# A tile's small batch of transposes first, and its copy ahead of the convolution, in the projections of a Mamba-2 layer

**Profile.** The page is one execution under the profiler, slowest core; times in us unless marked ns, Lnnn a source line. Parts: engine busy times, 40 slices in busy tenths (PEclk is TensorE's granted clock), DMA queues, the critical chain, the costliest instruction groups (busy, mean ns, idle before and its releaser), DMA issues.

```text
span 2925.9 us, 45972 instructions; the slowest of 8 cores (2910.7 to 2925.9 us)
## 1 busy us (share of the span) xinstructions
PE 2521.5 (86%) x17006; PEld 1350.7 (46%) x17006; DVE 1177.9 (40%) x1716; ACT 1048.9 (36%) x1437; POOL 408.8 (14%) x542
## 2 busy tenths in 40 slices
PE   1877888888999979799997778888889998879998
PEld 1444444444455534355553444444445554335554
DVE  0455288852431041432035544887443203133302
ACT  2645455540421041522044455555332203143201
POOL 1000444301011000011100014442001110000000
PEclk9899999998999999999999999999999999989999
DMA  9222311117466430266732223111136654013332
GB/s 197 41 37 45 71 52 62 55 45 124 76 118 118 88 90 4 46 118 116 152 76 40 37 44 91 59 55 48 40 56 118 118 110 104 1 29 57 60 62 90
DMA packets 69046, 215.96 MB, mean 74 GB/s; under 512 B 7776, under 2 KB 10208, under 8 KB 68832
## 3 DMA queue, kind: packets, MB, share of 16 engines
q0 software_dynamic: 42912, 151.28, 30.1%
q1 hardware_dynamic: 25920, 61.74, 6.1%
HBM read 332.78 MB, written 31.46 MB: 124 GB/s over the span
## 4 chain that ended last, share of the span: by engine, by line
PE 74%; issue 8%; DVE 8%; ACT 6%; DMA 3%; DVEq 0%; ACTq 0%; POOL 0%; SPq 0%; POOLq 0%
PE pa L443 69%; PE pm L443 6%; DVE arena L1231 4%; DVE arena L1228 2%; ACT arena L915 2%; ACT arena L1164 2%; ACT arena L942 1%; DMA arena<-ada_w 1%; DMA arena<-ssd_w_out 1%; DVE arena L1308 1%; DMA arena<-xT 1%; ACT arena L924 1%; DVE arena L1469 0%; ACT arena L934 0%; ACT arena L931 0%
## 5 line engine op out<-in xcount | busy, mean ns | idle before, releaser
L443 PE MATMUL pa<-arena 128*128 128x512 bf16 (+4 forms) x14354 | 2339.7, 322 | 151.0 <-DVE arena L1231 93.7
L443 PEld LDWEIGHTS pa<-arena 128*128 128x128 bf16 (+2 forms) x14354 | 1231.6, 100 | 1225.2 <-issue 379.1
L1231 DVE TENSOR_TENSOR arena<-arena 128x512 bf16<-128x512 bf16 (+5 forms) x568 | 415.6, 741 | 517.4 <-ACT arena L971 373.4
L1228 DVE SCALAR_TENSOR_TENSOR arena<-pa,arena 128x1279 f32<-128x1279 f32 (+3 forms) x164 | 203.6, 1256 | 635.2 <-PE pa L443 481.2
L443 PE MATMUL pm<-arena 128*128 128x2 bf16 (+3 forms) x2652 | 249.6, 218 | 242.7 <-ACT arena L915 113.5
L924 ACT ACTIVATE arena<-arena 128x1280 bf16<-128x1280 f32 (+1 forms) x90 | 95.0, 1055 | 662.0 <-DVE arena L1228 653.2
L971 ACT ACTIVATE arena<-pa 128x1280 f32<-128x1280 f32 x128 | 158.1, 1238 | 395.1 <-PE pa L443 395.1
L443 PEld LDWEIGHTS pm<-arena 128*128 128x128 bf16 x2652 | 130.4, 98 | 339.1 <-issue 304.4
L1164 ACT ACTIVATE arena<-pa 128x512 bf16<-128x512 f32 x320 | 191.1, 599 | 247.8 <-PE pa L443 232.6
L1231 DVE TENSOR_TENSOR arena<-pa,arena 128x512 bf16<-128x512 f32 (+3 forms) x308 | 196.8, 639 | 125.1 <-PE pa L443 124.7
L1228 DVE SCALAR_TENSOR_TENSOR arena<-arena 128x512 f32<-128x512 f32 (+4 forms) x294 | 183.6, 688 | 124.2 <-ACT arena L934 55.7
(11 more groups left out here) (42 smaller groups left out, 328.1 us busy)
## 6 DMA issues: line engine op xcount, KB each, us to landing
arena<-mlp_w POOLq DMA_DIRECT2D x128, 512.0 KB, 8.3
arena<-ada_w POOLq DMA_DIRECT2D x96, 512.0 KB, 6.8
st_out<-arena SPq DMA_DIRECT2D x80, 256.0 KB, 2.1
arena<-ssd_w_in POOLq DMA_DIRECT2D x32, 512.0 KB, 5.2
arena<-xT SPq DMA_DIRECT2D x16, 640.0 KB, 7.2
arena<-ssd_w_out POOLq DMA_DIRECT2D x16, 512.0 KB, 11.5
arena<-dftA SPq DMA_DIRECT2D x16, 512.0 KB, 8.6
x_spill<-arena SPq DMA_DIRECT2D x8, 640.0 KB, 8.3
```

Of the source, the lines that this page charges most:

```text
L443: return pe.matmul(out, lhsT, rhs, start=start, stop=stop, skip_group_check=True)
L1228: return dve.scalar_tensor_tensor(out=out, in0=in0, scalar=scalar, in1=in1, op0=op0, op1=op1)
L1231: return dve.tensor_tensor(out=out, in0=in0, in1=in1, op=op)
```

**Old kernel.**

| what | value |
|---|---|
| time, median (lowest to highest of 3) | 2925.69 us (2924.61 to 3062.9) |
| profiled execution: its own time | 2927.76 us |
| profiled execution: span of the slowest core (core 1) | 2925.9 us |
| TensorE busy (matmul) | 2521.5 us, 86% |
| VectorE / ScalarE / GpSimd busy | 1177.9 / 1048.9 / 408.8 us |
| 206.6 to 299.1 us (tiles 11 to 23 of layer 0), 92.53 us: TensorE, VectorE, ScalarE busy | 69.19, 48.98, 47.28 us |
| the same stretch: granted clock of TensorE, share of the DMA engines | 0.98, 0.28 |

**Computes.**

```python
def ssd_mixer(h, n_seg, h0_f, h0_b, w_in, conv_w, conv_b, ...):
    proj = h @ w_in
    z = proj[..., :D_INNER]
    xbc = proj[..., D_INNER:D_INNER + D_XBC]          # 3072 channels: x, B, C
    ...
    xbc = jax.nn.silu(centred_dwconv(xbc, conv_w, conv_b, n_seg))   # 3 taps along the tokens
    xs, Bm, Cm = ...                                   # split of xbc
    y_f, hf = ssd_scan(xs, dt[:, :, 0], A[0], Bm, Cm, h0_f)
    y_b, hb = ssd_scan(flip(xs), flip(dt[:, :, 1]), A[1], flip(Bm), flip(Cm), h0_b)
    y = y_f + flip(y_b) + d_skip[:, None] * xs
    y = y.reshape(b, L, D_INNER) * jax.nn.silu(z)
    return rmsnorm(y, norm_w) @ w_out, hf, hb
```

**Patch.** The small batch of a tile (blocks 8 and 9) is transposed first, into `PM[0]`; then the first large batch into `PM[1]`, and the second into `PM[0]`, which waits for VectorE's copy of the small one. VectorE makes that copy for tile t - 2 ahead of `conv(t)`, where it stood behind it. The projection that reuses a `PA` buffer waits for the last of VectorE's instructions that reads it ("n"), where it waited for the two small edge additions behind that as well. The other lines follow the new numbering of the semaphores.

```diff
@@ z (TensorE)
-                        pe.wait_ge(S["cvv"], at("cvv", j, 22 + zt - 6, "last"))
+                        pe.wait_ge(S["cvv"], at("cvv", j, 22 + zt - 6, "n"))
@@ project (TensorE)
-                        pe.wait_ge(S["cvv"], at("cvv", j, t - 2, "last"))
+                        pe.wait_ge(S["cvv"], at("cvv", j, t - 2, "n"))
@@ pm_free, to_tm (TensorE)
-                def pm_free(u):
-
-                    if u >= 2:
-                        n = "tm" if (u - 2) % 3 == 2 else "tma"
-                        pe.wait_ge(S[n], at(n, j, (u - 2) // 3, (u - 2) % 3))
+                def pm_free(t, b):
+
+                    if b == 1:
+                        pe.wait_ge(S["tm"], at("tm", j, t, 2))
+                    elif t:
+                        pe.wait_ge(S["tma"], at("tma", j, t - 1, 1 if b == 2 else 0))
                     else:
                         pe.wait_ge(S["hlT"], at("hlT", j, 1, 2))
...
-                    for b, (c0, n4) in enumerate(QUADS):
-                        u = 3 * t + b
-                        pm_free(u)
+                    for b in (2, 0, 1):
+                        c0, n4 = QUADS[b]
+                        out = PM[1] if b == 0 else PM[0]
+                        pm_free(t, b)
                         for q in range(n4):
...
-                                ins = mm(PM[u % 2][:, q * 128:(q + 1) * 128], src[:, c * 128:(c + 1) * 128], ident, q == 0, True)
+                                ins = mm(out[:, q * 128:(q + 1) * 128], src[:, c * 128:(c + 1) * 128], ident, q == 0, True)
...
-                        ins.then_inc(S["tr"], tick("tr", j, u))
+                        ins.then_inc(S["tr"], tick("tr", j, t, b))
@@ tm (ScalarE)
                     for b, (c0, n4) in enumerate(QUADS[:2]):
-                        u = 3 * t + b
-                        act.wait_ge(S["tr"], at("tr", j, u))
+                        act.wait_ge(S["tr"], at("tr", j, t, b))
                         copy(dst[:, c0:c0 + n4, f0:f0 + 128],
-                             PM[u % 2][:, 0:n4 * 128].rearrange("p (c f) -> p c f", c=n4)).then_inc(
+                             PM[1 - b][:, 0:n4 * 128].rearrange("p (c f) -> p c f", c=n4)).then_inc(
@@ tm (VectorE), and its place
-                    (c0, n4), u = QUADS[2], 3 * t + 2
-                    dve.wait_ge(S["tr"], at("tr", j, u))
+                    c0, n4 = QUADS[2]
+                    dve.wait_ge(S["tr"], at("tr", j, t, 2))
                     dve.tensor_copy(out=dst[:, c0:c0 + n4, f0:f0 + 128],
-                                    in_=PM[u % 2][:, 0:n4 * 128].rearrange("p (c f) -> p c f", c=n4)).then_inc(
+                                    in_=PM[0][:, 0:n4 * 128].rearrange("p (c f) -> p c f", c=n4)).then_inc(
...
                 for t in range(24):
-                    conv(t)
                     if t >= 2:
                         tm(t - 2)
+                    conv(t)
                 tm(22)
                 tm(23)
```

More of the change, by code:

```diff
@@ L712, in to_tm @@
                                 src = xTt[r % 2] if r < 4 else BgT[g % 2]
-                                ins = mm(PM[u % 2][:, q * 128:(q + 1) * 128], src[:, c * 128:(c + 1) * 128], ident, q == 0, True)
+                                ins = mm(out[:, q * 128:(q + 1) * 128], src[:, c * 128:(c + 1) * 128], ident, q == 0, True)
                             else:
-                                ins = mm(PM[u % 2][:, q * 128:(q + 1) * 128], BgT[g % 2][:, c * 128:(c + 1) * 128],
+                                ins = mm(out[:, q * 128:(q + 1) * 128], BgT[g % 2][:, c * 128:(c + 1) * 128],
                                          CgT[g][:, c * 128:(c + 1) * 128], q == 0, True)
-                        ins.then_inc(S["tr"], tick("tr", j, u))
+                        ins.then_inc(S["tr"], tick("tr", j, t, b))
                 heads()
@@ L1081, in conv_close @@
                         if was >= 0:
-                            act.wait_ge(S["tr"], at("tr", j, 3 * was + 2))
+                            act.wait_ge(S["tr"], at("tr", j, was, 1))
                     elif r == 4 and g >= 2:
-                        act.wait_ge(S["tr"], at("tr", j, 3 * (6 * (g - 2) + 5) + 2))
+                        act.wait_ge(S["tr"], at("tr", j, 6 * (g - 2) + 5, 1))
                     act.activation(out=out, in_=cvb[t % 2], func=AF.Silu).then_inc(S["cvs"], tick("cvs", j, t))
@@ L1147, in state_start @@
                     else:
-                        act.wait_ge(S["tr"], at("tr", j, 71))
+                        act.wait_ge(S["tr"], at("tr", j, 23, 1))
                     copy(hst[slot], src).then_inc(S["hbf"], tick("hbf", j, g, d, c))
```

**Outcome.** Faster: a run takes 2.6% less time than it did.

| | before | after |
|---|---|---|
| time, median | 2925.8 us | 2851.03 us (2850.72 to 2853.06) |
| ratio after/before, with its 95% interval | | 0.9743 (0.9731 to 0.9756) |
| span of the slowest core in the profiled execution | 2925.9 us (core 1) | 2849.5 us (core 4) |
| core 1, first to last middle tap of layer 0: loop over the 24 tiles | 160.92 us | 127.31 us |
| the same stretch: granted clock of TensorE | 0.98 | 1.00 |

The time fell by 75 us, 2.6%. Rows of after are from core 1, the core whose rows of before are shown.

A forecast was written before the change was run, and what follows sets the result against it. TensorE was taken to set the pace, waiting each tile for ScalarE's copy. 46 tiles x 1.22 us = 56 us, plus 5 us for rarer slow projections, made 61 us off: 2865 us, range 2850 to 2882.

The forecast's parts named there:

- 1.22 us removed a tile: From one projection's end to the next projection: 1.26 us estimated where 2.48 stood, so 1.22 us less a tile.
- The hand-over from TensorE to VectorE: After the small batch's two transposes: 0.2 us to reach VectorE; a slower one at 0.2 us a tile would cost 9 us.
- the term for the last transposes: Ahead of the next projection: four transposes filling an empty pipe take 0.38 us, where two took 0.27.
- The low clock: TensorE's projections: about one in nine takes 6.17 us instead of 4.49; rarer ones could save up to 10 us, 5 counted.
- the projection's buffer is no new limit: Middle tap and two additions end about 5 us after their projection; the next into that buffer starts after nearly 7.
- The count of 23 tiles a layer: Behind tile 23 the scan's opening waits for ScalarE anyway, so 23 tiles count in each of two layers: 46 x 1.22.
- The strongest way to slower: Denser TensorE work draws the low clock at every projection: 48 times 1.7 us, about 2950 us; chance of slower 0.02.

**Why the prediction was right.**

**The main cause.** TensorE sets the pace of this stage, and in each tile it waited 1.76 us for ScalarE to copy out the first batch of transposes, behind ScalarE's middle tap; now it waits 0.45 us for a copy by VectorE, which was idle then. That is 1.31 us a tile, and with 23 tiles in each of two layers 60 of the 75 us that came off. It is shown, not only argued: with extra copies in VectorE's queue that bring the wait to 1.78 us, and the new order otherwise in place, the kernel took 2917 us instead of 2851.

**Both halves were needed, as the prediction's argument has it.** It said that VectorE's copy replaces ScalarE's in TensorE's wait, and that VectorE is free at that moment. With the new order alone, the copy left behind the convolution, TensorE waits 5.42 us a tile and the kernel takes 3170 us. With the earlier copy alone and the old order, the wait for ScalarE stays at 1.76 us and the time at 2929 us. Neither half brings any gain; together they bring 2.6%.

**The sum was right in its terms and short in size.** The forecast was 2865 us, 61 us less than before; it was 75 less. The measured 2851 us lie only 1 us inside the low end of the forecast range (2850 to 2882): the mechanism was right, but that the number still fell into the range owes something to luck. Where the 14 us are:

- The step "1.22 us removed a tile" was too small. From one tile to the next it took 7.03 us, or 6.92 in some tiles, and takes 5.61 or 5.51 now: 1.42 less. The hand-over from TensorE to VectorE was estimated at 0.2 us and is 0.09 in the chain of waits, which is 0.11 of the missing 0.2. The rest is in the term for the last transposes, which counted 0.38 us for four where two had taken 0.27. Four cost the pace no more than two: in both kernels the last batch starts 0.23 or 0.34 us ahead of the next projection, while the batch ahead of the wait shrank from 0.61 us (eight transposes) to 0.50 (six). With the wait brought back to 1.78 us the pace was 6.94 and 6.83 us, still 0.09 less than before, which agrees. On 46 tiles the two make 9 us.
- The low clock was counted at 5 us. A slow projection costs 1.7 us. The 16 loops of before (8 cores, 2 layers) hold 33 of them, two or three each, and those of after hold none (granted clock 0.99 or 1.00 in all of them); for a core's two loops that is 7 us. Behind the loops, among the `z` projections, it went the other way: 5 slow ones on the 8 cores before, 10 after, which loses about 1 us a core. That leaves 6 us.
- The term "the projection's buffer is no new limit" was right, but for tile 2, which has no transposes ahead of it: the earlier release there is worth 0.4 us a layer. With the old, later release put back the kernel took 2850 and 2852 us, so the rest of that release is worth nothing.
- The count of 23 tiles a layer was about right: 21 of them lie in the loop. Behind it, where the last tiles are transposed, core 1's stretch to the start of the scan's outputs got 4.7 and 2.5 us shorter in the two layers (65.65 to 60.97, and 65.66 to 63.18). In layer 0 a slow projection went as well, 1.7 us. That leaves about 3 and 2.5 us, where the other two tiles would be 2.8. The one wait for ScalarE that is left, 1.39 us, stands there, ahead of the scan's opening, as the forecast had it.

By terms, 61 us forecast, 9 for the pace, 1 for the clock and 1 for tile 2 make 72. The spans of the eight cores fell by 67 to 84 us, 73.7 on average (core 1 by 84.3, of which 74.4 lie in these stages), so the cores differ by more than what is missing, and the last 2 to 3 of the 75 us are not assigned.

**The strongest way to slower did not happen.** The prediction named denser work drawing the low clock at every projection, and 2950 us. In the loop it is the reverse: with the denser work its granted clock went from 0.98 to 1.00, and with the new order alone, where the waits are longest (5.42 us), it fell to 0.78. It was at 0.50 (the 1.2 GHz level) in the first 3.8 us of a projection behind such a wait, which took 6.6 us instead of 4.5. The Trainium skill, in "TensorE: Matmul & The Clock Gate", section "HAM oscillation — how this bites in real kernels", describes a kernel that waits in every round and starts each round at the low clock; the run with the 5.42 us waits agrees.

**What stays open** is the clock's few microseconds in the kernel before. Waits of 1.76 us went with two or three slow projections in a loop, waits of 1.45 us (three extra copies) with none, but waits of 1.78 us in the new order with one in only half of the loops. Behind the loops, a single wait of 1.39 us was followed by a slow projection in 10 of 16 cases with the whole change, and in none of 16 with the old release of the projections' buffers put back. The Trainium skill, in "TensorE: Matmul & The Clock Gate", section "A second HAM failure mode: psum-queue depth-cycling", tells of short idle times between groups of matmuls that make the clock go back and forth; that fits the kernel before, but it does not say which lengths do it, and these runs do not settle it.

**What to carry to other kernels.**

When two engines drain the same small set of buffers, look at which engine's copy the pacing engine waits for, and what stands ahead of that copy in its queue: give the copy that is waited for to the engine that is idle then, make it the small one, and let the large batches drain under the next piece of work. Order on the producer and place in the consumer's queue are one change: either half alone here cost 244 us or brought nothing. To prove that a wait is what the time hangs on, lengthen it with harmless work of known cost and see whether the time follows.

**What the runs showed of the hardware.**

- A VectorE copy of 128x256 takes 0.42 us alone, but copies back to back start every 0.33 us: four took 1.42 us in the chain where 1.68 were reckoned. The Trainium skill, in "VectorE: DVE Perf Modes", section "The DRAIN you can't avoid", says that a next operation that is not held starts earlier; here the gain is 0.08 to 0.09 us a copy.
- A wait on TensorE's path costs more than its length once it is long: 3.66 us more wait a tile brought another 2.1 us, because the projection behind it ran partly at the 1.2 GHz level. In the loops, waits of 0.45 and 1.45 us a tile brought no such loss.
